# Tap layout of a depthwise convolution copied by 4 transfers of 128 rows instead of 16 of 32 rows

**Trace summary.** How to read it: one execution, slowest core, us unless ns; L and a number is a source line. 1 busy time by engine, 2 the same in 40 slices (tenths; PEclk the granted TensorE clock), 3 DMA queues, 4 the chain that set the end, 5 groups by cost and what they waited for, 6 DMA issues and landing times.

```text
span 1225.4 us, 28305 instructions; the slowest of 8 cores (1218.6 to 1225.4 us)
## 1 busy us (share of the span) xinstructions
PE 1110.0 (91%) x11032; PEld 857.6 (70%) x11032; DVE 708.0 (58%) x1041; ACT 475.8 (39%) x761; POOL 174.2 (14%) x334
## 2 busy tenths in 40 slices
PE   3599989999789997899789999899989999889994
PEld 2477777777557766777577777777757777667772
DVE  3277877765445554455547777776735555445544
ACT  2243343443334353344334444334334445334432
POOL 2022110112111110111201112111111111011110
PEclk9799999999899999999999999999999999999997
DMA  9957741228992445233597323212692334623220
GB/s 164 180 142 144 180 139 35 70 88 141 211 194 71 124 145 164 67 109 104 115 191 148 110 95 116 87 54 73 109 225 87 101 118 138 175 72 109 75 73 37
DMA packets 74755, 146.43 MB, mean 120 GB/s; under 512 B 10720, under 2 KB 44384, under 8 KB 74592
## 3 DMA queue, kind: packets, MB, share of 16 engines
q1 hardware_dynamic: 41056, 110.81, 29.0%
q0 software_dynamic: 33568, 33.82, 20.3%
HBM read 115.57 MB, written 40.50 MB: 127 GB/s over the span
## 4 chain that ended last, share of the span: by engine, by line
PE 63%; SPq 13%; DMA 9%; DVE 5%; ACT 4%; issue 4%; POOL 1%; DVEq 0%; ACTq 0%; POOLq 0%
PE U L306 44%; SPq L1142 13%; PE U L336 8%; PE U L391 6%; DMA BIG<-XEB 4%; DMA RING<-w_in 3%; PE HT L350 2%; DVE XEB L869 2%; ACT T L616 1%; DMA XT<-xp 1%; DVE U L699 1%; PE U L374 1%; DMA BIG<-st_d 1%; PE U L316 1%; ACT HB L499 1%
## 5 line engine op out<-in xcount | busy, mean ns | idle before, releaser
L306 PE MATMUL U<-H,RING 128*128 128x256 bf16 (+1 forms) x6336 | 683.2, 268 | 16.4 <-DMA RING<-w_in 7.1
L306 PEld LDWEIGHTS U<-H,RING 128*128 128x128 bf16 x6336 | 591.1, 98 | 86.0 <-issue 19.6
L336 PE MATMUL U<-RING,YB 128*128 128x512 bf16 x1088 | 245.7, 384 | 9.5 <-DVE YB L727 9.2
L336 PEld LDWEIGHTS U<-RING,YB 128*128 128x128 bf16 x1088 | 107.3, 99 | 139.7 <-issue 19.1
L699 DVE SCALAR_TENSOR_TENSOR U<-U,SM,GPOST 128x1024 f32<-128x1024 f32 x68 | 87.8, 1290 | 58.3 <-POOL SM L1004 57.6
L391 PE MATMUL U<-BIG,WP 128*32 128x256 bf16 (+1 forms) x2304 | 74.4, 293 | 40.1 <-DMA BIG<-XEB 39.3
L487 ACT ACTIVATE H<-HT 128x1024 bf16<-128x1024 bf16 x68 | 69.8, 1026 | 83.4 <-PE HT L350 83.4
L391 PEld LDWEIGHTS U<-BIG,WP 128*32 128x32 bf16 x2304 | 66.7, 105 | 50.0 <-issue 47.0
L516 ACT ACTIVATE T<-U 128x1024 bf16<-128x1024 f32 x68 | 69.5, 1021 | 72.2 <-PE U L336 66.8
L689 DVE SCALAR_TENSOR_TENSOR HB<-XT,SM,GPRE 128x1024 bf16<-128x1024 f32 x68 | 84.5, 1282 | 21.9 <-POOL SM L993 16.1
L990 POOL TENSOR_SCALAR SM<-SM 128x2 f32<-128x2 f32 (+1 forms) x36 | 8.7, 242 | 596.1 <-ACT HB L499 596.1
(11 more groups left out here) (88 smaller groups left out, 861.6 us busy)
## 6 DMA issues: line engine op xcount, KB each, us to landing
y_p<-XT SPq DMA_DIRECT2D x64, 512.0 KB, 3.2
RING<-w_in POOLq DMA_DIRECT2D x24, 1024.0 KB, 24.1
XT<-y_p SPq DMA_DIRECT2D x48, 512.0 KB, 4.5
BIG<-XEB SPq DMA_DIRECT2D x256, 71.8 KB, 2.1
XT<-xp SPq DMA_DIRECT2D x16, 512.0 KB, 5.8
RING<-w_out POOLq DMA_DIRECT2D x8, 1024.0 KB, 38.0
BIG<-XEB SPq DMA_DIRECT2D x32, 152.0 KB, 3.5
GPRE<-norm_pre SPq DMA_DIRECT2D x4, 512.0 KB, 6.8
```

Source lines behind the costliest of these rows:

```text
L306: ins = pe.matmul(u4(st, name)[:, g, :], lhsT=RING[:, slot(st, c), k, g * 128:(g + 1) * 128], rhs=H[:, st.si % 2, k, 0:st.n], start=(k == ...
L336: ins = pe.matmul(un(st, name)[:, hf * 512:(hf + 1) * 512], lhsT=YB[:, k, ti * 128:(ti + 1) * 128], rhs=RING[:, slot(st, 6 + hf), k, :], s ...
```

**Timings so far.**

- median of 3 runs: 1231.29 us (1229.93 to 1234.03)
- profiled execution: time, span of the slowest core: 1226.4 us, 1225.4 us
- spans of the eight cores: 1218.6 to 1225.4 us
- PE busy: 1110.0 us (91%)
- DVE, ACT, POOL busy: 708.0, 475.8, 174.2 us
- DMA: 146.43 MB, mean 120 GB/s
- chain that ended last: PE, SPq, DMA: 63%, 13%, 9%

**Reference program.**

```python
D_MODEL, BATCH, SEQ, DEPTH, DEC_BATCH, DEC_SEQ, CONV_D = 1024, 8, 2048, 4, 128, 8, 31

def causal_depthwise_conv(x, hist, w):     # x (B,T,C), hist (B,K-1,C), w (K,C)
    xe = jnp.concatenate([hist.astype(x.dtype), x], axis=1)
    y = lax.conv_general_dilated(xe, w[:, None, :].astype(x.dtype), window_strides=(1,),
        padding="VALID", dimension_numbers=("NWC", "WIO", "NWC"), feature_group_count=x.shape[-1])
    return y, xe[:, xe.shape[1] - (k - 1):]

def conformer_conv_mixer(za, zb, zg, hist, dw_w, dw_b, ln_g, ln_b):
    glu = za * jax.nn.sigmoid(zb)
    y, new_hist = causal_depthwise_conv(glu, hist, dw_w)
    y = layer_norm(y + dw_b.astype(y.dtype), ln_g, ln_b)
    return jax.nn.silu(y) * jax.nn.silu(zg), new_hist

def odd_layer(x, hist_d, pre_g, post_g, w_in, w_out, ...):
    z = jnp.einsum("btd,de->bte", rms_norm(x, pre_g), w_in)
    u, v, gc, za, zb, gd = jnp.split(z, 6, axis=-1)
    yc, vn = chunk_sgu_mixer(u, v, gc, ln_g, ln_b, w_s, b_s)
    yd, new_d = conformer_conv_mixer(za, zb, gd, hist_d, dw_w, dw_b, cln_g, cln_b)
    o = jnp.einsum("bte,ed->btd", jnp.concatenate([yc, yd], axis=-1), w_out)
    return x + rms_norm(o, post_g), new_d, vn
```

**Modification.** The 16 transfers of 32 partitions, one for each pair of shift and group of 32 features, become 4 transfers of 128 partitions, one for each group of features. Their source is a view in which each of 32 partitions is read four times, from element 0, 1, 2 and 3 on, so the rows read overlap. The rows of the tap layout are therefore numbered 4 x feature + shift instead of 32 x shift + feature, and the two constants that the weights are built from are ordered likewise on the host. The bytes moved, the length of each row, the products and their operands' shapes stay.

```diff
+    def shifted(st, j):
+
+        rows = XEB[32 * j:32 * j + 32, :]
+        return bass.AP(rows.tensor, rows.offset, [list(rows.ap[0]), [1, 4], [1, 4 * st.RL]])
...
             q.wait_ge(*S.xe.at(st.si))
-            for s_ in range(4):
-                for j in range(4):
-                    q.dma_start(out=RV[32 * s_:32 * s_ + 32, 4 * j * st.RL:4 * (j + 1) * st.RL],
-                                in_=XEB[32 * j:32 * j + 32, s_:s_ + 4 * st.RL]).then_inc(*S.rv.up(st.si if (s_, j) == (3, 3) else (st.si, s_, j), 16))
+            for j in range(4):
+                q.dma_start(out=RV[:, 4 * j * st.RL:4 * (j + 1) * st.RL], in_=shifted(st, j)).then_inc(
+                    *S.rv.up(st.si if j == 3 else (st.si, j), 16))
...
-        c_dw=f(taps.reshape(2, 8, 4, 16, 32).transpose(2, 4, 0, 1, 3).reshape(128, 256)),
+        c_dw=f(taps.reshape(2, 8, 4, 16, 32).transpose(4, 2, 0, 1, 3).reshape(128, 256)),
...
-        c_idrep=np.tile(0.5 * np.eye(32, dtype=np.float32), (4, 1)),
+        c_idrep=np.repeat(0.5 * np.eye(32, dtype=np.float32), 4, axis=0),
```

**Estimate beforehand.** The prediction took TensorE to bound the kernel, busy for 1110 of 1225.4 us. From 1231.3 us it took off 33 us of layout waits and added 3 us for other waits: 1201 us, between 1190 and 1224.

**Outcome.** The kernel now needs 1.0% less time.

| | before | after |
|---|---|---|
| median | 1230.61 us (1228.99 to 1234.03, 4 runs) | 1218.58 us (1217.68 to 1221.6, 4 runs) |
| ratio | | 0.9898, 95% interval 0.9878 to 0.9918 |
| profiled execution: span of the slowest core | 1225.4 us | 1220.6 us |
| mean span of the eight cores, same executions | 1222.1 us | 1209.9 us |
| wait of the convolution for its layout, mean of the eight cores | 34.7 us | 17.8 us |

The kernel became 1.0% faster, 12 us. Executions in which one die ran at a lower clock are in no ratio; of the kernel with one small copy, in the experiments, a single execution remained.

The account below looks back on a forecast made before the run.

Parts of the forecast that it names:

- Issuing sets the time, not the data: Layout copies before the convolution: 16 issues in 10.83 us, 0.68 us each, set its start; four would take 2.7 us.
- the prediction's way to slower: Layout copies: issuing goes by rows, four still need 10.8 us, the last lands in 4.5; 1274 us, chance of slower 0.08.
- all data lands 8.7 us after the first issue: Prompt step shown: the four transfers all land some 8.7 us after the first issue, ahead of the output projection's end.
- The sample steps may keep their waits: Convolution in the two sample steps: they move twice the bytes and may keep their waits for the layout.
- 2.4 us for each further 440 KB: Landing time of the layout copies, from 512 KB loads in 4.5 us and small copies in 2.1; 5.9 us for 1077 KB.
- 33 of the 39.3 us of waiting go: Convolution's waits for the tap layout in 18 odd steps, 2.2 us a step: 33 us removed of 39.3.
- Other waits take 3 us back: Next products' waits for HB, 29.2 us before, can grow once the convolution starts earlier; 3 us taken back.

Follow-up runs that it names:

- the kernel with one small copy: Against the kernel before: layout copies left out but for one of 18 KB a step, the convolution reading H instead; one execution, 1204.98 us.

**Why the size of the prediction was wrong and its direction right.**

The prediction was 1201 us, 30 less than before, from the reasoning that the issuing of the layout copies sets the convolution's start. The change brought 12 us (1230.61 to 1218.58, ratio 0.9898). The gain is that of the prompt steps, whose layout is now there before TensorE wants it. The main cause of the difference to the forecast is that in the two sample steps (the step of each odd layer that handles the 16 decode sequences) the four larger transfers, each of which reads 32 neighbouring partitions, are slower than the sixteen small ones, which costs about 12 us. With the sample steps alone put back to 16 transfers the kernel took 1206.1 us (0.9795); with the four transfers in the sample steps alone it was slower than before, 1238.0 us (1.0088).

- **"Issuing sets the time, not the data": right for the prompt steps.** Sixteen issues took 10.83 us, four take 4.68 us, not the 2.7 us that 0.68 us each would give: the first two take 0.55 and 0.60 us, the third and fourth 1.53 and 1.86. This did no harm, since the data lands later still. Nor does issuing go by rows, the prediction's way to slower, by which the four would have needed 10.8 us. The estimate that all data lands 8.7 us after the first issue was good: 7.9 us in the mean of the ordinary prompt steps, 11.4 before. Renumbering the rows with 16 transfers gave 0.9989 (0.9977 to 1.0001), so the gain comes from the fewer and larger transfers, not from the layout.

- **"The sample steps may keep their waits": the step that failed.** The sum left their waits at what they were and put no loss on them. They did not stay, they went from 2.27 and 1.81 us to 5.95 and 5.80 (mean of the cores). The estimate took the time for large transfers from loads that fill 128 partitions, 2.4 us for each further 440 KB. By it the 2432 KB of a sample step need 2.1 us and 13 us more, 15 us, which is already longer than the 14.3 us before; the prediction wrote this estimate down for the prompt steps alone. The measured figure is 17.8 us, longer still, and 17.9 us to the last landing in the mean of both steps and all cores. With what they read spread over all partitions the same bytes landed in 8.8 us, so it is the reading of 32 neighbouring partitions at a time that makes them slow.

- **What makes them slow** was found by elimination. The packets of the sample steps' copies, rows of 4864 bytes, took 338 ns in the mean before and 424 ns after the change. With all four rows of a feature read from its first element, so that none starts at an odd one, it stayed at 424 ns. Four reads of each partition with the 32 partitions spread over all 128 made it 212 ns and the whole kernel 0.9739 of before; 128 partitions read once each made it 193 ns and 0.9746. So neither the odd start of a row nor the fourfold reading matters, but how near the 32 partitions lie. These two runs leave out the layout's right content; no run reads spread partitions and computes the right result. Why sixteen small transfers of neighbouring partitions are less slow was not shown: the kernel before ran through the four feature groups of 32 partitions from one transfer to the next, so those in flight can read different groups, while the change finishes one group before it begins the next. Issuing the four transfers for the groups 0, 2, 1, 3, which alternates the halves of the partitions, speaks for this: it made the mean 359 ns and the kernel 1211.8 us (0.9841), 0.6 of the 1.0% lost, though it changed the prompt steps' order too. The Trainium skill, page SBUF — State Buffer, section Door 1: The DMA port swizzle, has partitions 0 to 63 behind 8 of 16 ports, and every fourth partition reaches all 16 by its table; by that rule the first two transfers of a step share one half of the ports and so do the last two. The run with the partitions spread agrees (424 to 212 ns), but no run here measures a port. That transfers which follow each other gain by reading different halves (359 ns) is shown by the run alone.

- **"33 of the 39.3 us of waiting go": over-sized.** The 39.3 us were those of one core, the largest of eight; the mean is 34.7. They were divided by 18 to 2.2 us a step, but they lie unevenly: eight ordinary prompt steps wait under 0.6 us each, and the long ones are in the first steps of a layer (4.8 and 4.9 us), in the last step of layer 1, in which weights are loaded at the same time (5.7 us), and behind a sample step (3.1 us). The prompt steps lost 24.0 us of waiting, the sample steps gained 7.7, so 16 net.

- **"Other waits take 3 us back": the size was 6.3 us in the mean of the cores.** The one named, for the next step's normalised rows, grew by 1.2 (30.0 to 31.2 us) and that of the sample steps' v projection for VectorE by 1.9 (2.9 to 4.8). With all but one 18 KB copy a step left out, and so all 34.7 us of waits for the layout gone, the mean span fell by 26.7 us: other waits grew by 15.7, which leaves 19.0 us less waiting, and the other 7.7 us go with 19.7 us less at the lower clock. A wait taken away here was worth about three quarters of itself, but only with the clock's part in it.

- **The clock was not in the sum at all.** TensorE's granted clock has two levels here, 2.4 and 1.2 GHz. In all, the time at 1.2 GHz stayed the same (73.2 and 73.0 us, mean of the cores), which hides two moves: about 15 us less outside the stretches around the sample steps, where the prompt steps' waits went, and 15 us more around the two sample steps (5.5 and 5.6 to 13.7 and 12.4), where TensorE stood still for 6 us. Putting the sample steps back took 18 us of it away. The mean span fell by 9.7 us then, of which 5.7 are all waits together; 4.0 us are left for the clock. Two profiled executions are compared here, so this is rough; between before and the run that read 128 partitions it is 10.2 us for 27.2 us at the lower clock. The Trainium skill, page TensorE: Matmul & The Clock Gate, section Terms, prices time at the lower clock at one half. That would be an estimate of 9 us for these 18, and the traces leave 4.0; that part of the time is spent waiting would explain it and is not shown.

**What to carry to other kernels.**

Merging transfers saves issues, but look at which partitions the merged transfers read together: many small transfers in a mixed order can be faster than a few large ones that each read 32 neighbours. Price each kind of step by itself, since a change that is right for steps of 1.1 MB can be wrong for steps of 2.4 MB in the same loop. Take a wait's size from the mean of the cores and its spread over the steps, not from one core's total, and never from the share of a queue in the chain: SyncE fell from 13% to 1% of it for 1% of time.

**What the runs showed of the hardware that was not expected.**

- Copies within the on-chip memory that read 32 neighbouring partitions: 424 ns in the mean for a packet of 4864 bytes, 17.9 us for all four transfers of a sample step; the same with 32 partitions four apart: 212 ns and 8.8 us; from 128 partitions: 193 ns and 8.4 us. The transfers, their bytes and their destination were the same.
- A source that starts at an odd 2-byte element cost nothing: 424 ns with and without the shift.
- SyncE's issue of a transfer is not of fixed length. The first two of the four take about 0.55 and 0.60 us in most steps, the third and fourth about 1.5 and 1.7 us in a prompt step and 4.4 and 2.7 us in a sample step (medians over the cores), while the transfers ahead are still being moved; where the partitions read lie four apart, these two take 1.1 and 1.5 us in the sample step. Two lines, of all copies of the layout and of the stores behind those of the first sample step:

```profile
L1146 SPq DMA_DIRECT2D BIG<-XEB x72: 548/629/4524, 300.1 to 1174.4; - x72
457.87 3.59 SPq L1150 DMA_DIRECT2D cd_n<-T  x1
```

  (the first: min, median and max in ns; both after, core 6). The issue of that store, of the convolution's new rows, took 3.59 us there, and 0.52 us before.
- Longer waits go with a lower clock: in the 35 us around the first sample step, with waits of 2.3 us for the layout and 1.5 us for VectorE ahead of the projection v, core 6 had a granted clock of 0.95; with waits of 5.5 and 3.0 us it had 0.83. Which of the two counts for how much is not separated.
